# Moving six norms of block 1 behind the products, spreading the modulation units over the FFNs, and loading weights ahead of the parameters

## What was changed

Norms 0, 2, 3, 4, 6 and 7 are taken out of the inputs. The inputs of the next stage become `x * gain`, split into high and low as soon as each tile of `x` is final, and the sums of squares and the spread of the root run between matmuls of that stage's first unit. The reciprocal root multiplies the results: the gate product, once more the gated product, or the PLE gate's result. That is two more VectorE operations for each G unit of the four FFNs of block 1, and one for each gate unit of the PLE stage. In block 1, the batches that stood at these norms are now single modulation units behind every second (or so) unit of an FFN. At the start the loads of units 0 to 3 are issued before the parameters, whose transposes and copies move behind unit 1; a small load `gain0` brings the first norm's gains. Cut to its core:

```diff
--- before.py
+++ after.py
...
+def batch_places():
+
+    out = []
+    for l in range(DEPTH):
+        k = l * K_LAYER
+        out.append(tuple(k + j for j in ((3, 5, 7, 9) if l else (8, 10, 13, 15))))
+        if l:
+            out.append(tuple(k + j for j in (15, 17, 19, 21)))
+        out += [(k + K_MIX,) * BATCH, (k + K_GATES,) * BATCH, tuple(k + K_FFN2 + j for j in (3, 5, 7, 9))]
+    return out + [(k,) * BATCH for k in (
...
+        K_SECOND, K2_CONV, K2_CONV + 4, K2_PW2, K2_FFN2, K2_L1, K2_KV, K2_KV + 5, K2_FFN4)]
...
+def ring_order():
+
+    out = []
+    for k in range(K2_END):
+        out.append((k, None))
+        out += [(None, i) for i, place in enumerate(PLACES) if place == k]
+    return out
...
+def deferred(norm):
+
+    return norm < 4 * DEPTH and norm % 4 != 1
...
+        def unscaled(norm):
+
+            return (Hh, Hl) if norm % 4 == 3 else (Fh, Fl)
+
+        def inverse_root(norm):
+
+            return Rr[:, T:2 * T] if norm % 4 == 3 else Ss[:, T:2 * T]
...
+            with nc.allow_non_contiguous_dma(reason="a column of gains"):
+                sp.dma_start(gain0[:], A["ffn1_norm"][0].rearrange("(c p) -> p c", p=P)).then_inc(gain_in, 16)
...
             def wait_for_slot(u):
 
-                if u.batch_member() is None:
-                    sp.wait_ge(lo_done, u.raw_free())
+                if u.raw < 4:
+                    return
+                k, i = RING[u.raw - 4]
+                if i is None:
+                    sp.wait_ge(lo_done, Unit(k).lo_done(1))
                 else:
...
+                        if u.k == 4:
+                            load_params()
...
+            def linear(u, xh, xl, n, kc_n=C, ready=None, tiles=(0, 1), together=True, between={}):
...
+            def norm_between(norm, sums_at=4, spread_at=7):
+
+                def both_sums():
+                    sums(norm, False, T)
+                    sums(norm, True, T)
+
+                def spread_norm():
+                    spread_roots(4, number(norm), T)
+                return {sums_at: both_sums, spread_at: spread_norm}
...
+                        if kind == "G" and norm is not None:
+                            uh, ul = unscaled(norm)
+                            first = g == 0 and i == 0
+                            if first and norm == 0:
+                                linear(u, part(uh, n, 1), part(ul, n, 1), n, ready=u_ready(norm), together=False,
+                                       between=norm_between(0, 12, 15))
+                            else:
+                                linear(u, part(uh, n, 1), part(ul, n, 1), n, ready=u_ready(norm) if first else None,
+                                       between=norm_between(norm) if first else {})
...
+                        if u.k == 1:
+                            turn_params()
+                        if u.k in P_TURN_AT:
+                            turn_patch(P_TURN_AT[u.k])
+                        if u.k in MEMBER_AT:
+                            b, m = MEMBER_AT[u.k]
+                            modulation(b, (m,))
+                        if u.k in TURN_AT:
+                            turn_modulation(TURN_AT[u.k])
+                if deferred(after):
+                    return
                 if next_stage is None:
...
-            sums(0, False, T)
-            sums(0, True, T)
...
+            pe.wait_ge(turned_out, 4)
+
+            def turn_params():
...
-                norm_sums(l * 4 + 2, T, l * K_LAYER + K_FFN2)
-                ffn(l * K_LAYER + K_FFN2, l * 2 + 1, l * 4 + 2, T, l * 4 + 3, l * K_LAYER + K_PLE)
-
...
+            def unscaled_high(norm_i, i):
+
+                uh, gain = unscaled(norm_i)[0], gain_of(norm_i)
+                for t in range(2):
+                    kc = 2 * i + t
+                    ins = nc.scalar.activation(uh[:, 1, kc, :], Xx[:, kc, :], ACT.Copy, scale=gain(kc))
+                ins.then_inc(uh_done, 1)
...
+            def deferred_norm(norm_i):
+
+                act.wait_ge(ss_done, norm_i + 1)
+                nc.scalar.activation(Rr[:, 0:T // 4], ps[:, 4, 0:T // 4], ACT.Sqrt, bias=eps[:, 0:1], scale=1.0 / D) \
+                    .then_inc(std_done, 1)
+                tanh_table()
+                act.wait_ge(rb_done, number(norm_i))
+                nc.scalar.activation(inverse_root(norm_i), ps[:, 4, 0:T], ACT.Copy).then_inc(r_there, 1)
...
+                        if kind == "G" and norm is not None:
+                            act.wait_ge(a_done, fi * FC + g * 8 + (i + 1))
...
+            act.wait_ge(gain_in, 16)
             for i in range(4):
                 act.wait_ge(turned_out, i + 1)
+                unscaled_high(0, i)
+                if i == 1:
+                    hi(Unit(0), 0)
+            hi(Unit(0), 1)
+            for i in range(4):
                 squares(0, i, T)
...
+            def unscaled_low(norm_i, i):
+
+                dve.wait_ge(uh_done, 4 * ordinal(norm_i) + (i + 1))
+                (uh, ul), gain = unscaled(norm_i), gain_of(norm_i)
+                for t in range(2):
+                    kc = 2 * i + t
+                    ins = stt(ul[:, 1, kc, :], Xx[:, kc, :], gain(kc), uh[:, 1, kc, :].bitcast(F32), ALU.mult, ALU.subtract)
...
+                        last = g == 2 and kind == "O"
+                        if kind == "G" and norm is not None:
+                            if g == 0 and i == 0:
+                                dve.wait_ge(r_there, ordinal(norm) + 1)
+                            r = inverse_root(norm)
+                            dve.wait_ge(mm_done, u.mm_done(0))
+                            V.tensor_tensor(Ss[:, 0:n], bank(u, 0, n), r, ALU.mult).then_inc(a_done, 1)
+                            lo(u.later(2), 0)
+                            done = fi * FC + g * 8
+                            dve.wait_ge(tanh_done, done + (i + 1))
+                            stt(Ss[:, 0:n], Tt[:, u.par, 0:n], 1.0, Ss[:, 0:n], ALU.add, ALU.mult)
+                            dve.drain()
+                            V.tensor_tensor(Ss[:, 0:n], Ss[:, 0:n], r, ALU.mult)
+                            dve.drain()
+                            dve.wait_ge(mm_done, u.mm_done(1))
+                            V.tensor_tensor(Pp[:, u.par, 0:n], Ss[:, 0:n], bank(u, 1, n), ALU.mult) \
+                                .then_inc(banks_free[u.par], 1)
+                            lo(u.later(2), 1)
+                            dve.wait_ge(fh_done, done + (i + 1))
+                            V.tensor_tensor(Fl[:, 0, i, :], Pp[:, u.par, 0:n], Fh[:, 0, i, :].bitcast(F32), ALU.subtract) \
+                                .then_inc(f_done, 1)
+                            continue
...
+                        if last and i >= 1 and deferred(after):
+                            unscaled_low(after, i - 1)
...
+            unscaled_low(0, 0)
+            lo(Unit(0), 0)
+            unscaled_low(0, 1)
+            lo(Unit(0), 1)
+            for i in (2, 3):
+                unscaled_low(0, i)
...
+                    V.tensor_tensor(two(Pp[:, j % 2, :]), pair(u), r2, ALU.mult).then_inc(banks_free[u.par], 1)
```

More of the change, by code:

```diff
@@ L70 @@
 BATCH = 4
[L71 to L78, removed]
+def batch_places():
[8 more added lines that the diff above has]
+        K_SECOND, K2_CONV, K2_CONV + 4, K2_PW2, K2_FFN2, K2_L1, K2_KV, K2_KV + 5, K2_FFN4)]
+BATCHES = batch_places()
+PLACES = [k for places in BATCHES for k in places]
+assert len(PLACES) == 2 * MOD_UNITS and PLACES == sorted(PLACES)
+BATCH_AT = {places[0]: b for b, places in enumerate(BATCHES) if places[0] == places[-1]}
+SPREAD = {b: places for b, places in enumerate(BATCHES) if places[0] != places[-1]}
+MEMBER_AT = {k: (b, m) for b, places in SPREAD.items() for m, k in enumerate(places)}
+P_TURN_AT, P_HIGH_AT, P_LOW_AT = ({l * K_LAYER + K_FFN2 + j: l for l in range(DEPTH)} for j in (26, 28, 29))
+COPY_AT = {places[-1] + 1: b for b, places in SPREAD.items()}
+TURN_AT = {places[-1] + 2: b for b, places in SPREAD.items()}
+KEEP_AT = {places[-1] + 3: b for b, places in SPREAD.items()}
+def ring_order():
[4 more added lines that the diff above has]
+    return out
+RING = ring_order()
+RAW_OF_UNIT = {k: r for r, (k, i) in enumerate(RING) if i is None}
+RAW_OF_MOD = {i: r for r, (k, i) in enumerate(RING) if i is not None}
 class Unit:
@@ L97, in held @@
     def held(self):
-        return self.k - 1 in BATCH_AFTER or self.k == K2_WO + 1
+        return self.k - 1 in BATCH_AT or self.k == K2_WO + 1
     def raw_full(self):
         return 32 * (self.raw // 4 + 1)
[L106 to L112, removed]
     def split_free(self, t):
@@ L307, in build @@
         sqa_done = sem("sqa_done")
+        gain_in, uh_done, u_there, r_there, a_done, ple_tanh = (
+            sem(n) for n in ("gain_in", "uh_done", "u_there", "r_there", "a_done", "ple_tanh"))
         rs_done, rb_done = sem("rs_done"), sem("rb_done")
@@ L414, in _ @@
[L414 to L425, removed]
@@ L692, in _ @@
             pe.wait_ge(ones_there, 1)
```

(129 more changed lines are left out.)

220 lines of the change are left out of this document (129 added, 91 removed).

## The computation

```python
for i in range(DEPTH):
    x = x + 0.5 * swiglu_ffn(rms_norm(x, ffn1_norm[i]), ffn1_w_in[i], ffn1_w_out[i])      # norm 4i
    h = rms_norm(x, mix_norm[i])                                                          # norm 4i + 1
    ...                                  # RG-LRU branch, forgetting attention, merge, w_o
    x = x + 0.5 * swiglu_ffn(rms_norm(x, ffn2_norm[i]), ffn2_w_in[i], ffn2_w_out[i])      # norm 4i + 2
    gate = jax.nn.sigmoid(rms_norm(x, ple_norm[i]) @ ple_w_gate[i] + ple_b_gate[i])       # norm 4i + 3
    x = x + gate * (p[i] @ ple_w_proj[i])
```

## Baseline

| | before |
|---|---|
| median of 3 runs | 3329.41 us (3328.5 to 3331.13) |
| the profiled execution | 3330.55 us, its span 3328.8 us |
| TensorE (PE) busy | 3181.1 us (96%) |
| VectorE (DVE) busy | 1913.6 us (57%) |
| ScalarE (ACT) busy | 1346.4 us (40%) |
| share of the chain that ended last | PE 80%, DVE 10%, ACT 4% |
| mean granted TensorE clock | 0.975 of full speed |
| read from HBM | 474.57 MB, 143 GB/s over the span |

### One profiled run, no edit

One profiled execution on the slowest core, in us unless ns is written; L12 is line 12 of the kernel. 1 busy time (PEld: TensorE's weight loads), 2 busy tenths in 40 slices (PEclk: granted clock), 3 DMA queues, 4 the chain that ended last, 5 costly groups with the idle time before them and its releaser, 6 DMA issues.

```text
span 3328.8 us, 49855 instructions
## 1 busy us (share of the span) xinstructions
PE 3181.1 (96%) x21085; PEld 2799.8 (84%) x21085; DVE 1913.6 (57%) x2983; ACT 1346.4 (40%) x2046; POOL 2.3 (0%) x6
## 2 busy tenths in 40 slices
PE   7999899998999899998999999899999999999999
PEld 7999799998998889997888866578887888874898
DVE  5567656556557666556434379853335433455555
ACT  4445344445444444445322242432223222337544
POOL 0000000000000000000000000000000000000000
PEclk8999899999999999998999999999999999999999
DMA  6675437666665537657333343253334333242563
GB/s 194 181 209 159 159 126 213 185 195 199 188 201 173 180 102 208 187 166 220 102 102 89 89 127 101 88 140 89 102 92 124 114 89 101 89 140 76 165 184 108
DMA packets 671175, 478.86 MB, mean 144 GB/s; under 512 B 21487, under 2 KB 670057, under 8 KB 670953
## 3 DMA queue, kind: packets, MB, share of 16 engines
q1 hardware_dynamic: 670953, 475.68, 47.8%
HBM read 474.57 MB, written 1.05 MB: 143 GB/s over the span
## 4 chain that ended last, share of the span: by engine, by line
PE 80%; DVE 10%; ACT 4%; DVEq 3%; DMA 1%; issue 1%; SPq 0%; ACTq 0%
PE ps L560 24%; PE ps L562 24%; PE ps L561 24%; DVE Pp L1436 3%; DVE wl L1443 3%; DVEq L1895 2%; ACT wh L1048 2%; PE ps L634 1%; PE ps L999 1%; DMA raw<-in_ada_w 1%; DVEq L1486 1%; PE ps L976 1%; DVE Hl L1436 1%; PE ps L617 1%; ACT L1060 1%
## 5 line engine op out<-in xcount | busy, mean ns | idle before, releaser
L1443 DVE TENSOR_TENSOR wl<-raw,wh 128x1024 fp32r<-128x1024 f32 x780 | 951.2, 1224 | 920.2 <-ACT wh L1048 919.5
L1048 ACT ACTIVATE wh<-raw 128x1024 fp32r<-128x1024 f32 x780 | 816.5, 1057 | 1477.6 <-PE ps L562 1410.6
L560 PE MATMUL ps<-Hh,wh 128*128 128x256 f32 (+1 forms) x4048 | 1305.1, 322 | 44.4 <-DVE Hl L1436 13.8
L562 PE MATMUL ps<-Hh,wl 128*128 128x256 f32 (+1 forms) x4048 | 1287.3, 318 | 0.0
L561 PE MATMUL ps<-Hl,wh 128*128 128x256 f32 (+1 forms) x4048 | 1287.1, 318 | 0.0
L560 PEld LDWEIGHTS ps<-Hh,wh 128*128 128x128 f32 x4048 | 785.7, 194 | 111.0 <-issue 37.8
L561 PEld LDWEIGHTS ps<-Hl,wh 128*128 128x128 f32 x4048 | 786.1, 194 | 49.6 <-issue 2.4
L562 PEld LDWEIGHTS ps<-Hh,wl 128*128 128x128 f32 x4048 | 784.8, 194 | 48.2
L560 PE MATMUL ps<-Fh,wh 128*128 128x256 f32 (+1 forms) x1824 | 582.0, 319 | 13.2 <-DVE Fl L1805 7.7
L561 PE MATMUL ps<-Fl,wh 128*128 128x256 f32 (+1 forms) x1824 | 580.7, 318 | 0.0
L562 PE MATMUL ps<-Fh,wl 128*128 128x256 f32 (+1 forms) x1824 | 580.6, 318 | 0.0
(11 more groups left out here) (273 smaller groups left out, 1895.4 us busy)
## 6 DMA issues: line engine op xcount, KB each, us to landing
raw<-in_ffn_w_in SPq DMA_DIRECT2D x176, 512.0 KB, 5.2
raw<-in_ffn_wi SPq DMA_DIRECT2D x176, 512.0 KB, 5.2
raw<-in_ada_w SPq DMA_DIRECT2D x144, 512.0 KB, 4.5
raw<-in_w_in SPq DMA_DIRECT2D x112, 512.0 KB, 4.8
raw<-in_ffn_w_out SPq DMA_DIRECT2D x64, 512.0 KB, 4.3
raw<-in_ffn_wo SPq DMA_DIRECT2D x64, 512.0 KB, 4.3
raw<-in_ffn_w_out SPq DMA_DIRECT2D x32, 384.0 KB, 3.5
raw<-in_ffn_wo SPq DMA_DIRECT2D x32, 384.0 KB, 3.6
```

The costliest lines, as they stand in the source:

```text
L560: nc.tensor.matmul(o, wh[:, u.par, kc, w], xh(kc), start=(kc == 0), stop=False)
L562: return nc.tensor.matmul(o, wl[:, u.par, kc, w], xh(kc), start=False, stop=(kc == kc_n - 1))
L1048: nc.scalar.activation(tile_of(wh[:, u.par], t), tile_of(raw[:, u.slot], t), ACT.Copy) \
L1443: V.tensor_tensor(tile_of(wl[:, u.par], t), tile_of(raw[:, u.slot], t), tile_of(wh[:, u.par], t).bitcast(F32), ALU.subtract).then_inc(lo_d ...
```

## On the chip

The kernel needs nearly the same time, 0.17% less.

| | before | after |
|---|---|---|
| median of 20 runs each | 3333.02 us (3328.5 to 3341.07) | 3327.7 us (3322.91 to 3332.11) |
| the profiled execution, its span | 3330.55 us, 3328.8 us | 3331.19 us, 3329.4 us |
| VectorE busy | 1913.6 us | 1967.4 us |
| mean granted TensorE clock | 0.975 | 0.979 |

The ratio is 0.9983, with a 95% interval of 0.9976 to 0.9990: 5.7 us faster (3.3 to 8.0), where the forecast's sum was 38 us. The two profiled executions differ by 0.6 us the other way.

What follows compares the result with a forecast made beforehand. TensorE was taken to bound block 1's FFNs. Of 97 us shortfall, 51 stay and 46 could go; less 5 us for VectorE and 3 us for transfers, the net gain is 38 us: 3291 us, range 3276 to 3309 us.

Steps and rivals of the forecast that it cites:

- a shortfall of matmuls at the start and around the norms: Block 1: fewer matmuls start there than in pure streaming, about 97 us at 0.179 us each, lower clock included.
- what would stay: Block 1: 51 us of the 97 us shortfall remain, from moved modulation batches, norm work and the start.
- what each norm still needs: Sums, spread of the root and turning stay, an estimated 2.3 us at each of five norms, 11 us.
- VectorE the limit: In the PLE stage, additional products and low parts make VectorE the limit, at an estimated cost of 5 us.
- Modulation units in the FFNs: Block 1's FFNs: five moved batches still cost 20 us, and their raised transfers add 3 us of waiting.
- waiting for transfers: Modulation units every second unit raise transfers to about one and a half times 184 GB/s, costing 3 us.
- 20 us only move: Five modulation batches cost 3.9 us each wherever they stand, so moving them from the norms saves none of it.
- VectorE's two more operations in a G unit: Block 1's FFNs: VectorE's work rises from 3.7 to 4.6 us of a 5.7 us unit, which fits with its drains.
- The rival that priced them at 0.6 us for each of 88 units: Drains and waits stretch VectorE's chain to 6.3 us per G unit, losing 53 us, time 3344 us; slower: chance 0.04.
- Norms 2 and 6: Shortfall of 10 us at norm 2, norm 6 estimated alike; 2.3 us stays at each norm.
- The start: Kernel start: shortfall 31 us, of which 20 stay for token load and turning, first split, cold clock and parameters' transposes.

## Review

### Why the prediction was wrong

The prediction summed a shortfall of matmuls at the start and around the norms, 97 us, took off what would stay, and expected the kernel 38 us faster. It became 5.7 us faster (ratio 0.9983, 0.9976 to 0.9990).

- **The main cause is at the two PLE stages (four gate units each, with a projection unit behind every one), whose own pace was credited to the norms and which then became slower.** For norms 3, 4 and 7 with these stages the prediction took 46 us of shortfall, left 7 us for what each norm still needs, and so credited 39 us, less 5 us for "VectorE the limit": 34 us. The traces show 5.2 us: 82.18 to 75.80 us around norms 3 and 4, and 72.88 to 74.05 us, a loss, around norm 7, although three batches of modulation units had left them. That is 29 us of the 36 by which block 1's traces miss the forecast (32 by the timed runs).

  Two terms failed. First, the three holes shrank by 18.5 us and not by 39: some 16 us of the shortfall stood inside the stages, which took 35.6 us each from the first gate unit to the last projection unit, where full pace would be an estimated 27.4 us (5.76 us a gate unit, a quarter of it a projection unit). Second, what was priced at 5 us cost 13.3: the stages became 5.8 and 2.3 us longer, norms 8 and 9, which the change does not touch, 4.8 us (25.26 to 30.02), and the first units of layer 2 0.5 us.

  The product with the root, which now frees the banks, waits in VectorE's queue behind a split that waits for ScalarE's split, and ScalarE's next split waits behind the tanh for that product: gate units follow each other every 9.1 to 10.7 us for 8.0 to 9.0 before. With norms 3 and 7 put back on the inputs, and all else as changed, the kernel took 3320.5 us for 3327.7, and the two stretches 7.4 us less: moving these two norms behind the products cost time. With the splits of the projection units cut to the tiles that are used, the stretches took 9.8 us less (3319.2 us). With both, 16.5 us less (3312.7 us).

  The prediction sized its term by busy time: in the window from 745 to 780 us VectorE was busy only 22.7 of 35 us in the changed kernel, and ScalarE 19.8, both less than before (27.0 and 22.6). The timelines show two queues that wait for each other, about 1.9 us each way in a period; no run changed their order alone, so how much of the 13.3 us is the order is not shown.

- **Modulation units in the FFNs: right in kind, 26.7 us where 20 and 3 were forecast.** The prediction moved the batches at 3.9 us each, plus 3 us of waiting for transfers. Measured: a unit with a member behind it is followed 6.85 us later instead of 5.76, and the next is 0.09 us longer: 1.18 us twenty times. The batches' turning costs 0.44 us five times, and the transposes of `p`, which moved too, 0.44 us twice. In the FFNs there was no waiting for transfers at all, at up to 248 GB/s. With half of the rounds of matmuls left out, each batch gave back 1.77 us. At the norms, leaving out the same matmuls gave 3.7 us (0.7 to 6.7) timed, and 0.9 us in the traces, where exposed ones would give 8.9. And with norms 3 and 7 on the inputs, their holes are 12.9 us without a batch in them and were 11.9 and 12.0 with one. So the step "20 us only move" failed too: where a norm's chain is the longer one the batch in its hole had been nearly free, and it is paid in full in the FFN. No run had the norms moved and the batches left in place, so what the spreading costs by itself is not shown.

- **VectorE's two more operations in a G unit: right.** They cost nothing in the FFNs. Units with nothing put between them start every 5.76 us before and after. The rival that priced them at 0.6 us for each of 88 units did not come about.

- **Norms 2 and 6: about right.** The prediction's terms came to 15.4 us for both (10 us of shortfall less 2.3 each) with their batches gone, and the traces show 18.0 (33.38 to 25.12 and 34.86 to 25.12 us). These norms stand ahead of a full unit of 5.76 us, under which the last tile, the squares and the root can hide: the first unit of FFN2 follows the last of the mixer without a gap, and is 2.1 us longer for the sums and the spread.

- **The start: 6.5 us where 11 were forecast.** The first matmul came 14.8 us earlier (13.72 for 28.55 us), but the first unit took 13.6 us for 7.9. It ran on a clock still rising (0.70 granted from 12 to 16 us, 0.87 to 20 us), waited 2.11 us for the root (22.7 to 24.8 us), and in this wait the clock fell to 0.50, that is 1.2 GHz, until 30 us. The parameters' transposes then held up the second unit, which took 8.3 us. The prediction had named the cold clock and the transposes, but not the wait for the root and the second fall of the clock, and left 20 of 31 us where 24.5 stayed. TensorE's waits in that stretch of the timeline:

```profile
13.72 0.55 PE L613 MATMUL ps<-Fh,wh 128*128 128x256 f32 x1 [3.70 <-issue]
16.90 0.43 PE L613 MATMUL ps<-Fh,wh 128*128 128x256 f32 x1 [0.27 <-DVE Fl L1573]
20.99 0.43 PE L653 MATMUL ps<-Tt,ones 128*32 128x64 f32 x16 [0.52 <-ACT Tt L1172]
24.80 1.97 PE L674 MATMUL ps<-Rr,co 128*128 128x64 f32 x8 [2.11 <-DVE Rr L1619]
```

The account in the traces: -6.5 at the start, -18.0 at norms 2 and 6, -5.2 around the PLE stages, +26.7 in the FFNs, +0.7 in the mixers, -2.35 us for block 1 (rounded). The difference to the timed 5.7 us is within what the traces of unchanged code scatter (block 2 took 1750.9 to 1758.0 us in eight traces). Open is how strongly the queues already held the PLE stages before: cutting the splits in the kernel before gave 8.7 us (4.3 to 13) timed, and 3.5 us in its traced stretches.

### What to carry to other kernels

A shortfall against pure streaming holds the pace of the stage beside the hole of the norm; take the hole from the units' start times on both sides, and the stage's pace by itself, before crediting a change with both: here 16 of 46 us were the stage's pace. A scale that moves from the inputs to the results closes the hole where a long unit follows to hide the root under (norms 2 and 6, 18.0 us in the traces with their batches out; no run moved these two alone), and costs where the result's buffers are then freed by an operation in a queue that two engines pass back and forth (norms 3 and 7, 7.4 us in the traces): follow the queues' order for one period, since their busy share does not show it. Work that fills a gap at a norm is largely free, and in the middle of a saturated stream it is paid in full; filler should leave a gap only when the gap is closed by the same change.

### What the hardware showed that I had not expected

- Matmuls into different groups of 32 PSUM partitions ran side by side: four took 0.64 us, one 0.62, eight 1.07. Leaving out three of four saved 0.02 us.
- The clock can fall again soon after the start: it was granted 0.98 from 20 to 24 us, TensorE then waited 2.11 us (until 24.80), and in that wait the clock fell: it was granted 1.00 from 22.7 to 23.8 us and 0.50 from 23.9 to 30.
- Modulation units between FFN units raised the transfers to 248 GB/s (900 to 950 us) from 177, with no wait of TensorE for data.
